# A hybrid decoder block on eight cores: the rotary tables built before the input normalisation, and the output projection taken column block by column block

## The chip, the cores and the metric

The kernel runs on all eight NeuronCores of one Trainium2 chip. The host gives each core half of the tokens of one of four sequences. The time is the device time of the slowest core in microseconds (us). In the rows PE is TensorE's matmuls, PEld its weight loads, DVE is VectorE, ACT ScalarE, POOL GpSimd, and SP the engine that issues every DMA of this kernel; SPq is its queue.

## The reference

```python
xn = rms_norm(h, norm_w[layer])
proj = xn @ w_in[layer]
q, k, v, z_attn, z_ssd, xbc, dt_raw, gate_logits = jnp.split(proj, split_idx, axis=-1)
q = partial_rope(q.reshape(grp), positions)      # cos/sin of positions * inv_freq
k = partial_rope(k.reshape(grp), positions)
attn = dilated_mixture_attention(q, k, v)
y_attn = (attn * silu(z_attn)) @ w_attn_br[layer]
y_ssd = ssd_mixer(xbc, z_ssd, ...) @ w_ssd_br[layer]
merged = gates[:, :, 0] * y_attn + gates[:, :, 1] * y_ssd
h = h + merged @ w_out[layer]
return rms_norm(h, final_norm_w)
```

Per core there are 2,048 tokens of context, of which the last 1,024 are put out. The model width is 2,048.

## The kernel before, in words

One stream of work per core, in this order.

**Input normalisation** (L269 to L293). Sixteen tiles of 128 tokens. SP loads x into one of two buffers, ACT squares and sums it (L278) and takes a root (L282), DVE scales (L280, L283, L284), PE transposes 16 pieces (L289), and DVE writes the result into `xnT` (L291), which holds 16 x 2,048 bf16 per partition.

**Rotary tables** (L315 to L351). After a barrier, at which every engine, SP too, waits for all earlier work, SP loads the positions, and 18 DVE operations on 32 partitions x 2,048 and two ACT sines make the tables `Stab` and `Ctab`.

**Attention** (four batches of heads), **SSD** (eight groups) and **gates**: projections from `xnT`, whose weights come by `load_w`. That helper loads two halves of 1 MB into two staging buffers `wst`, and DVE casts them (L227, or L230 with a scale) into one of two bf16 buffers `wbf`. It returns the current block and starts the next one of a recorded list, so one block is always prefetched. A matmul that uses a block waits for the cast of both its halves.

**Merge** (L781 to L803). The SSD result is reloaded into the memory of `xnT`; eight passes over blocks of 256 columns multiply it by `w_sb` (L264), scale and gate it (DVE L795, POOL L796), multiply the attention result by `w_ab`, gate it (DVE L802) and add both into `mT` (POOL L803).

**Output projection** (L806 to L834). All of `w_out` is loaded in 16 pieces of 1 MB through `wst` and cast into the memory of `xnT` (L813). Its first cast needs PE to be done with the SSD result. Then, for each of eight tiles of 128 tokens, PE makes 4 x 16 matmuls of 512 columns into four banks of PSUM (L821). DVE adds the x that SP has loaded (L824), ACT squares (L826) and takes a root (L828), DVE scales (L827, L829, L830), and SP writes the tile out.

The order on each engine and queue is the order in which the Python code calls it. Every engine works strictly in that order, and semaphore waits are derived from named keys: an operation waits for the last writer of each key it reads and for the readers and the writer of each key it writes. `Ctab`, `xnT`, `mT` and `accden` are such keys; one key stands for the whole tensor.

Of the kernel before, what the change touches and what calls it, by code (L numbers as in the profile page):

```python
# [6 lines left out]
F32 = mybir.dt.float32  # L7
BF16 = mybir.dt.bfloat16
I32 = mybir.dt.int32
AF = mybir.ActivationFunctionType  # L10
ALU = mybir.AluOpType

D = 2048
T = 2048
NB = T // 128
NO = 1024
KC = D // 128
# [4 lines left out]
TWO_PI = 2.0 * math.pi  # L22
# [100 lines left out]
def build(dbg=None, stop=None, wplan=None):  # L123
# [49 lines left out]
    def bank(i, n=1):  # L173
        return ps[:, i * 512:(i + n) * 512]

    def bkeys(i, n=1):
        return tuple("ps%d" % j for j in range(i, i + n))

    def carve(off, shape, dt):
        n = 1  # L180
        for s_ in shape[1:]:
            n *= s_
        assert shape[0] == 128
        if dt == F32:
            ap = arena[:, off // 2: off // 2 + 2 * n].bitcast(F32)
            nb = 4 * n
        elif dt == I32:
            ap = arena[:, off // 2: off // 2 + 2 * n].bitcast(I32)
            nb = 4 * n
        else:  # L190
            ap = arena[:, off // 2: off // 2 + n]
            nb = 2 * n
        assert off + nb <= ARENA_B, (off, nb)
        if len(shape) == 3:
            ap = ap.rearrange("p (a b) -> p a b", a=shape[1])
        elif len(shape) == 4:
            ap = ap.rearrange("p (a b c) -> p a b c", a=shape[1], b=shape[2])
        return ap
# [36 lines left out]
    def load_w(sname, r0, nkc, segs, scale_col=None):  # L235
        spec = (sname, r0, nkc, tuple(segs), scale_col)
        i = wstate["i"]
        wstate["i"] += 1
        if wplan is None:
            wrec.append(spec)  # L240
            return _issue_w(spec, i % 2)
        assert wplan[i] == spec, (i, wplan[i], spec)
        cur = wstate["ready"] if wstate["ready"] is not None else _issue_w(spec, i % 2)
        wstate["ready"] = _issue_w(wplan[i + 1], (i + 1) % 2) if i + 1 < len(wplan) else None
        return cur
# [8 lines left out]
    def proj_fm(wb, kb, ct, nkc_list, rhs_fn, rkey, tiles=(0, 1), b0=None, first=True, last=True):  # L254
# [12 lines left out]
                i += 1  # L267
        return bank(b0, 2), bkeys(b0 + tiles[0], len(tiles))

    xin_s = [carve(i * 8192, [128, D], F32) for i in range(2)]  # L270
    xsb_s = [carve(16384 + i * 4096, [128, D], BF16) for i in range(2)]
    nwT = cst[:, C_NWT:C_NWT + KC]
# [27 lines left out]
    def dbg_dump(name, ap2d, keys, dt):  # L300
        if dbg == name and not dbg_done[0]:
            dbg_done[0] = True
            shp = list(ap2d.shape)
            o = nc.dram_tensor("dbg", shp, dt, kind="ExternalOutput").ap()
            S.dma("sp", o, ap2d, reads=keys, sem="ddbg")
            raise _Stop()

    def phases():
# [5 lines left out]
        Kp = carve(24576, [128, 2, T], BF16)  # L314
        Vt = carve(32768, [128, 16, 256], BF16)  # L315
        zs_s = [carve(40960, [128, 2, NO], BF16), carve(75776, [128, 2, NO], BF16)]
        Ctab = carve(45056, [128, T], F32)
        Stab = carve(53248, [128, T], F32)
        qcs = carve(61440, [128, 2, 1024], BF16)
        PT = [carve(65536 + i * 1024, [128, 512], BF16) for i in range(2)]  # L320
        tmpf = carve(67584, [128, T], F32)

        posi = tmpf.bitcast(I32)
        S.dma("sp", posi[0:32, :], pos_d[:, :], writes=("tmpf",), sem="dconst")
        ang = Ctab
        S.op("dve", lambda: V.tensor_copy(out=ang[0:32, :], in_=posi[0:32, :]), reads=("tmpf",), writes=("Ctab",))
        S.op("dve", lambda: V.tensor_scalar(out=ang[0:32, :], in0=ang[0:32, :], scalar1=cst[0:32, C_INVF:C_INVF + 1], scalar2=1.0 / TWO_PI,
                                            op0=ALU.mult, op1=ALU.mult), reads=("Ctab", "cst"), writes=("Ctab",))

        def frac_sin(dst, dkey, shift):  # L330
            raise NotImplementedError

        u_ap = ang[0:32, :]
        tf = tmpf[0:32, :]
        ti = tmpf.bitcast(I32)[0:32, :]
        st_ap = Stab[0:32, :]
        for which in ("sin", "cos"):
            shift = 0.0 if which == "sin" else 0.25
            dst = st_ap if which == "sin" else u_ap
            dkey = "Stab" if which == "sin" else "Ctab"  # L340
            S.op("dve", lambda: V.tensor_scalar(out=dst, in0=u_ap, scalar1=shift, scalar2=None, op0=ALU.add), reads=("Ctab",), writes=(dkey,))
            S.op("dve", lambda: V.tensor_copy(out=ti, in_=dst), reads=(dkey,), writes=("tmpf",))
            qf = qcs.bitcast(F32) if False else None
            kf = kfull[0:32, 0:T]
            S.op("dve", lambda: V.tensor_copy(out=kf, in_=ti), reads=("tmpf",), writes=("accden",))
            S.op("dve", lambda: V.tensor_tensor(out=dst, in0=dst, in1=kf, op=ALU.subtract), reads=(dkey, "accden"), writes=(dkey,))
            S.op("dve", lambda: V.tensor_scalar(out=kf, in0=dst, scalar1=0.0, scalar2=None, op0=ALU.is_lt), reads=(dkey,), writes=("accden",))
            S.op("dve", lambda: V.tensor_tensor(out=dst, in0=dst, in1=kf, op=ALU.add), reads=(dkey, "accden"), writes=(dkey,))
            S.op("dve", lambda: V.tensor_scalar(out=kf, in0=dst, scalar1=1.0, scalar2=None, op0=ALU.is_ge), reads=(dkey,), writes=("accden",))
            S.op("dve", lambda: V.tensor_tensor(out=dst, in0=dst, in1=kf, op=ALU.subtract), reads=(dkey, "accden"), writes=(dkey,))  # L350
            S.op("act", lambda: A.activation(out=dst, in_=dst, func=AF.Sin, scale=-6.283184, bias=3.141592), reads=(dkey,), writes=(dkey,))  # L351
        dbg_dump("rope", Ctab[0:32, :], ("Ctab",), F32)
        dbg_dump("ropes", Stab[0:32, :], ("Stab",), F32)

        masks = cbf[:, C_MASK:C_MASK + 256]
        SCALE = 128.0 ** -0.5
# [412 lines left out]
        for tt2 in range(1):  # L769
# [33 lines left out]
                    S.op("pool", lambda: P.tensor_tensor(out=mT[:, dtile, :], in0=u1, in1=u2[ct], op=ALU.add), reads=("u1", "u2%d" % ct), writes=("mT",))  # L803
            if dbg == "merged" and tt2 == 0:
                dbg_dump("merged", mT[:, :, :].rearrange("p k t -> p (k t)"), ("mT",), BF16)
            for c256 in range(8):  # L806
                for h0 in range(0, 16, 8):
                    stg = wctr[0] % 2
                    wctr[0] += 1
                    ks = "wst%d" % stg  # L810
                    S.dma("sp", WST[stg][:, :, :], w_o[h0 * 128:(h0 + 8) * 128, c256 * 256:(c256 + 1) * 256].rearrange("(k p) c -> p k c", p=128),
                          writes=(ks,), sem="dw%d" % stg)
                    S.op("dve", lambda: V.tensor_copy(out=Wo_sb[:, h0:h0 + 8, c256 * 256:(c256 + 1) * 256], in_=WST[stg][:, :, :]), reads=(ks,), writes=("xnT",))  # L813
            for tb in range(8):
                tg = tb
                xr, kxr = xres[tb % 2], "xres%d" % (tb % 2)
                S.dma("sp", xr, x[(T - NO) + tg * 128:(T - NO) + (tg + 1) * 128, :], reads=(), writes=(kxr, "AT_sb"), sem="dx%d" % (tb % 2))
                b0 = 4 * (tb % 2)
                for n in range(4):
                    for kc in range(KC):  # L820
                        S.op("pe", lambda: PE.matmul(out=bank(b0 + n), lhsT=mT[:, kc, tb * 128:(tb + 1) * 128], rhs=Wo_sb[:, kc, n * 512:(n + 1) * 512],  # L821
                                                     start=(kc == 0), stop=(kc == KC - 1)),
                             reads=("mT", "xnT"), writes=bkeys(b0 + n), signal=(kc == KC - 1))
                S.op("dve", lambda: V.tensor_tensor(out=xr, in0=bank(b0, 4), in1=xr, op=ALU.add), reads=bkeys(b0, 4) + (kxr,), writes=(kxr,))  # L824
                ss2 = stat[:, 48:49]
                S.op("act", lambda: A.activation(out=obuf, in_=xr, func=AF.Square, accum_out=ss2), reads=(kxr,), writes=("obuf", "ss2"))  # L826
                S.op("dve", lambda: V.tensor_scalar(out=ss2, in0=ss2, scalar1=1.0 / D, scalar2=EPS, op0=ALU.mult, op1=ALU.add), reads=("ss2",), writes=("ss2",))  # L827
                S.op("act", lambda: A.activation(out=ss2, in_=ss2, func=AF.Sqrt), reads=("ss2",), writes=("ss2",))  # L828
                S.op("dve", lambda: V.reciprocal(out=ss2, in_=ss2), reads=("ss2",), writes=("ss2",))  # L829
                S.op("dve", lambda: V.scalar_tensor_tensor(out=obuf, in0=xr, scalar=ss2, in1=fnw_b, op0=ALU.mult, op1=ALU.mult),  # L830
                     reads=(kxr, "ss2", "fnw_b", "obuf"), writes=("obuf",))
                S.dma("sp", out[tg * 128:(tg + 1) * 128, :], obuf, reads=("obuf",), sem="dout")
# [72 lines left out]
```

How the kernel before makes its waits and increments, by code:

```python
    def _wait(self, e, deps):  # L50
        best = {}
        for (s, v) in deps:
            if s == "Epe" and e == "pe":
                continue
            if v > best.get(s, 0):
                best[s] = v
        for s, v in best.items():
            if self.seen[e].get(s, 0) >= v:
                continue
            assert v <= self.cnt[s], (e, s, v, self.cnt[s])
            self.eng[e].wait_ge(self.sems[s], v)
            self.seen[e][s] = v
# [19 lines left out]
    def op(self, e, fn, reads=(), writes=(), signal=True):  # L82
        pr = tuple(k for k in reads if k.startswith("ps"))
        if pr:
            reads = tuple(k for k in reads if not k.startswith("ps"))
            writes = tuple(writes) + pr
        self._wait(e, self._deps(reads, writes))
        ins = fn()
        s = "E" + e
        if signal:
            self.cnt[s] += 1
            ins.then_inc(self.sems[s], 1)
            d = (s, self.cnt[s])
        else:
            d = (s, self.cnt[s] + 1)
        self._record(d, reads, writes)
        return ins
# [10 lines left out]
    def barrier(self):  # L108
        for e in self.ENG:
            for s, v in self.cnt.items():
                if v > 0 and s != "E" + e and self.seen[e].get(s, 0) < v:
                    self.eng[e].wait_ge(self.sems[s], v)
                    self.seen[e][s] = v
        self.lastw = {}
        self.readers = {}
# [1 line left out]
    def finish(self):  # L117
        for s, v in self.cnt.items():
            if not s.startswith("E") and v > 0:
                self.eng["sp"].wait_ge(self.sems[s], v)
```

## Time and profile before

| | us |
|---|---|
| median of 3 runs | 4682.98 |
| the three runs | 4901.18, 4682.98, 4616.06 |
| the profiled execution, its own time | 4534.65 |
| span of its slowest core (core 6) | 4533.5 |
| spans of the eight cores | 4513.2 to 4533.5 |

The page's first part gives the busy time of each engine over the whole span, the fourth the chain of waits that ended last. Starts in the timeline are us from the start of the span. All rows of the profile below are of core 6.

### The profile page before, as it was taken

Reading aid. Unit: us, or ns where it says so; the run is one execution under the profiler, and the core shown is the slowest. Engines: PE = TensorE matmul, PEld = TensorE weight load, DVE = VectorE, ACT = ScalarE, POOL = GpSimd, SP = SyncE. Lnnn points to the kernel's source line nnn. Section 1 sums busy time; section 2 is a strip of 40 time slices with the busy share of each in tenths; the row PEclk is TensorE's granted clock in tenths of the full one; section 3 lists DMA queues with packets and bytes.
Section 4 is the critical chain, followed back from the end, with each engine's and each line's share of the span. In section 5 each row is a group of like instructions: output and inputs, shape, how many; then the busy total and the mean of one; then the engine's idle time right before and its main releaser. Section 6 shows DMA issues by size and latency. Waiting matters only on the chain.

```text
span 4533.5 us, 43836 instructions; the slowest of 8 cores (4513.2 to 4533.5 us)
## 1 busy us (share of the span) xinstructions
PE 3016.6 (67%) x16696; PEld 1594.4 (35%) x16696; DVE 1760.7 (39%) x1601; ACT 1042.5 (23%) x1192; POOL 616.5 (14%) x476
## 2 busy tenths in 40 slices
PE   2688888888879358367367376475485484459947
PEld 2355554555545125124124134133133143124423
DVE  5523334323334434434334334334334344325533
ACT  3122222221214124123123223232232232200001
POOL 0000000000000320310311311311202302313300
PEclk9988889899889579578578687587687696679979
DMA  4321223122212022022022021021021021055553
GB/s 154 96 74 56 79 80 93 58 73 79 73 58 85 3 72 75 4 71 75 9 72 69 22 72 56 28 65 56 29 66 55 29 83 38 31 183 167 168 175 139
DMA packets 310352, 336.69 MB, mean 74 GB/s; under 512 B 8800, under 2 KB 295520, under 8 KB 305888
## 3 DMA queue, kind: packets, MB, share of 16 engines
q1 hardware_dynamic: 310144, 333.87, 23.8%
q8 instruction: 136, 2.23, 0.2%
q14 instruction: 72, 0.59, 0.0%
HBM read 306.58 MB, written 27.26 MB: 74 GB/s over the span
## 4 chain that ended last, share of the span: by engine, by line
PE 50%; DVE 19%; issue 10%; ACT 8%; POOL 7%; DMA 5%; DVEq 0%; SPq 0%; POOLq 0%; ACTq 0%
PE ps L264 28%; PE ps L471 6%; PE ps L602 5%; DVE arena L557 4%; POOL arena L663 3%; DVE arena L655 3%; DVE arena L643 2%; POOL arena L685 2%; PE ps L660 2%; POOL arena L634 2%; ACT arena L662 1%; ACT arena L566 1%; DMA arena<-x 1%; PE ps L640 1%; DVE arena L494 1%
## 5 line engine op out<-in xcount | busy, mean ns | idle before, releaser
L264 PE MATMUL ps<-xnT,wbf 128*128 128x512 bf16 x7424 | 1795.7, 406 | 167.6 <-DVE arena L643 52.7
L264 PEld LDWEIGHTS ps<-xnT,wbf 128*128 128x128 bf16 x7424 | 755.0, 103 | 1195.3 <-issue 453.9
L557 DVE SCALAR_TENSOR_TENSOR arena<-arena,cst_s 128x2048 f32<-128x2048 f32 x144 | 338.6, 2351 | 343.4 <-ACT arena L554 333.1
L634 POOL TENSOR_TENSOR arena<-arena 128x512 bf16<-128x512 bf16 x128 | 133.7, 1044 | 2443.7 <-DVE arena L623 2443.7
L227 DVE CAST wbf<-wst 128x2048 bf16<-128x2048 f32 (+1 forms) x202 | 248.5, 1230 | 293.3 <-DMA wst<-w_in 212.6
L471 PE MATMUL ps<-wbf,xnT 128*128 128x256 bf16 x2368 | 263.2, 273 | 0.0
L471 PEld LDWEIGHTS ps<-wbf,xnT 128*128 128x128 bf16 x2368 | 250.7, 123 | 16.5 <-issue 10.2
L602 PE MATMUL ps<-wbf,xnT 128*128 128x256 bf16 x2048 | 238.2, 282 | 24.3 <-ACT arena L566 24.3
L669 PE MATMUL ps<-arena 128*128 128x64 bf16 x512 | 37.5, 237 | 304.4 <-POOL arena L663 304.4
L663 POOL TENSOR_TENSOR arena<-arena 128x1024 bf16<-128x1024 f32 x64 | 149.6, 2338 | 563.1 <-ACT arena L662 563.1
L602 PEld LDWEIGHTS ps<-wbf,xnT 128*128 128x128 bf16 x2048 | 206.5, 101 | 55.1 <-issue 25.4
L660 PE MATMUL ps<-arena,cbf 128*128 128x512 bf16 x256 | 104.1, 500 | 163.2 <-DVE arena L655 163.2
L692 PE MATMUL ps<-cbf,arena 128*128 128x128 bf16 x256 | 36.2, 292 | 263.2 <-DVE arena L686 263.2
L373 DVE TENSOR_TENSOR arena<-ps,arena 32x1024 bf16<-32x1024 f32 (+1 forms) x72 | 78.7, 1093 | 336.6 <-ACT arena L372 288.2
L679 DVE TENSOR_TENSOR arena<-ps,arena 128x512 f32<-128x512 f32 x64 | 44.2, 691 | 423.9 <-PE ps L678 423.9
L640 PE MATMUL ps<-arena 128*128 128x512 bf16 x120 | 72.5, 604 | 190.7 <-POOL arena L634 190.7
L383 ACT ACTIVATE arena<-ps 32x1024 bf16<-32x1024 f32 (+1 forms) x72 | 66.1, 917 | 444.5 <-PE ps L381 444.5
L559 ACT ACTIVATE arena<-arena 128x2048 bf16<-128x2048 f32 x48 | 91.7, 1911 | 299.1 <-DVE arena L557 299.0
L662 ACT ACTIVATE arena<-ps 128x1024 f32<-128x1024 f32 x64 | 65.5, 1023 | 398.5 <-PE ps L660 398.1
L821 PE MATMUL ps<-xnT,arena 128*128 128x512 bf16 x512 | 113.5, 386 | 60.7 <-DVE xnT L813 60.7
L655 DVE TENSOR_TENSOR arena<-cbf,arena 128x1024 bf16<-128x1024 bf16 x128 | 153.7, 1242 | 0.0
L669 PEld LDWEIGHTS ps<-arena 128*128 128x128 bf16 x512 | 29.1, 124 | 349.4 <-issue 349.4
(134 smaller groups left out, 3008.9 us busy)
## 6 DMA issues: line engine op xcount, KB each, us to landing
wst<-w_in SPq DMA_DIRECT2D x176, 1024.0 KB, 7.5
wst<-w_sb SPq DMA_DIRECT2D x32, 1024.0 KB, 6.3
arena<-x SPq DMA_DIRECT2D x24, 1024.0 KB, 6.4
wst<-w_in SPq DMA_DIRECT2D x32, 512.0 KB, 4.3
wst<-w_o SPq DMA_DIRECT2D x16, 1024.0 KB, 6.4
Gd<-arena SPq DMA_DIRECT2D x64, 128.0 KB, 1.7
YGT<-arena SPq DMA_DIRECT2D x16, 512.0 KB, 3.0
xnT<-YGT SPq DMA_DIRECT2D x4, 2048.0 KB, 10.7
```

The lines of the kernel that those rows point to most:

```text
L227: S.op("dve", lambda: V.tensor_copy(out=wb[:, h0:h0 + n, 0:c], in_=WST[st][:, 0:n, 0:c]), reads=(ks,), writes=(kb,))
L264: S.op("pe", lambda: PE.matmul(out=bank(b0 + tt), lhsT=wb_[:, kc, ct * 128:(ct + 1) * 128], rhs=rhs_fn(koff + kc, tt), start=(first and i ...
L471: S.op("pe", lambda: PE.matmul(out=oap, lhsT=xnT[:, kc, t0:t0 + d * 127 + 1:d], rhs=wb[:, kc, 0:256], start=(kc == 0), stop=(kc == KC - 1) ...
L557: S.op("dve", lambda: V.scalar_tensor_tensor(out=cacc, in0=xraw[:, k:k + T], scalar=cst[:, C_CW + cti * 4 + k:C_CW + cti * 4 + k + 1], in1 ...
L602: S.op("pe", lambda: PE.matmul(out=bank(bz)[:, ci * 256:(ci + 1) * 256], lhsT=xnT[:, kc, c * 128:(c + 1) * 128], rhs=wb[:, kc, 0:256], sta ...
L634: S.op("pool", lambda: P.tensor_tensor(out=xdtd2[c % 3].rearrange("p (j q) -> p j q", j=8), in0=xs3_of(c), in1=dtv[:, 3, c8].unsqueeze(2). ...
L640: S.op("pe", lambda: PE.matmul(out=bank(1), lhsT=B_tm[:, c, :], rhs=xdtd2[c % 3], start=True, stop=True), reads=("B_tm", "xdtd%d" % (c % 3 ...
L655: S.op("dve", lambda: V.tensor_tensor(out=daU[:, hl, :, :], in0=U_b.unsqueeze(1).to_broadcast([128, 8, 128]), in1=dahl[:, hl, c8].unsqueez ...
L660: S.op("pe", lambda: PE.matmul(out=bank(5 + half), lhsT=SL_b, rhs=daU[:, hl, half * 4:(half + 1) * 4, :], start=(hl == 0), stop=(hl == 1)) ...
L662: S.op("act", lambda: A.activation(out=Dexp, in_=bank(5, 2).rearrange("p (j l) -> p j l", j=8), func=AF.Exp), reads=bkeys(5, 2), writes=(" ...
L663: S.op("pool", lambda: P.tensor_tensor(out=MT, in0=Dexp, in1=CBm.unsqueeze(1).to_broadcast([128, 8, 128]), op=ALU.mult), reads=("Dexp", "C ...
L821: S.op("pe", lambda: PE.matmul(out=bank(b0 + n), lhsT=mT[:, kc, tb * 128:(tb + 1) * 128], rhs=Wo_sb[:, kc, n * 512:(n + 1) * 512], start=( ...
```

## The change

Two edits. The rotary tables are built ahead of the input normalisation instead of behind it and behind the barrier; their scratch memory moves from the attention's accumulator to a piece that the normalisation does not use, and the position load has a semaphore of its own. The output projection no longer gathers `w_out` in `xnT`: it goes through `load_w` like every other weight, in eight blocks of 256 columns. For each block PE makes 8 x 16 matmuls of 256 columns with the token tiles of `mT` as the stationary operand, and ACT copies each result of 128 x 256 as float32 into `hacc`, which takes the memory of `xnT`. The eight tiles of residual and final norm come after all blocks and read `hacc`.

```diff
@@ after proj_fm, ahead of the input normalisation
+    Ctab = carve(45056, [128, T], F32)
+    Stab = carve(53248, [128, T], F32)
+    tmpf = carve(67584, [128, T], F32)
+    kscr = carve(24576, [128, T], F32)
+    posi = tmpf.bitcast(I32)
+    S.dma("sp", posi[0:32, :], pos_d[:, :], writes=("tmpf",), sem="dpos")
...
+    for which in ("sin", "cos"):
...
+        kf = kscr[0:32, :]
+        S.op("dve", lambda: V.tensor_copy(out=kf, in_=ti), reads=("tmpf",), writes=("Kp",))
...
+        S.op("act", lambda: A.activation(out=dst, in_=dst, func=AF.Sin, scale=-6.283184, bias=3.141592), reads=(dkey,), writes=(dkey,))
@@ phases(), behind the barrier
-        S.dma("sp", posi[0:32, :], pos_d[:, :], writes=("tmpf",), sem="dconst")
...
-        for which in ("sin", "cos"):
...
@@ output projection
+            hacc = xnT[:, :, :].rearrange("p k t -> p (k t)").bitcast(F32).rearrange("p (b d) -> p b d", b=8)
+            oq = 0
             for c256 in range(8):
-                for h0 in range(0, 16, 8):
-                    stg = wctr[0] % 2
-                    wctr[0] += 1
-                    ks = "wst%d" % stg
-                    S.dma("sp", WST[stg][:, :, :], w_o[h0 * 128:(h0 + 8) * 128, c256 * 256:(c256 + 1) * 256].rearrange("(k p) c -> p k c", p=128),
-                          writes=(ks,), sem="dw%d" % stg)
-                    S.op("dve", lambda: V.tensor_copy(out=Wo_sb[:, h0:h0 + 8, c256 * 256:(c256 + 1) * 256], in_=WST[stg][:, :, :]), reads=(ks,), writes=("xnT",))
+                wo, ko = load_w("w_o", 0, 16, [(c256 * 256, 256)])
+                for tb in range(8):
+                    pb = 4 + (oq % 4)
+                    oq += 1
+                    for kc in range(KC):
+                        S.op("pe", lambda: PE.matmul(out=bank(pb)[:, 0:256], lhsT=mT[:, kc, tb * 128:(tb + 1) * 128], rhs=wo[:, kc, 0:256],
+                                                     start=(kc == 0), stop=(kc == KC - 1)),
+                             reads=("mT", ko), writes=bkeys(pb), signal=(kc == KC - 1))
+                    S.op("act", lambda: A.activation(out=hacc[:, tb, c256 * 256:(c256 + 1) * 256], in_=bank(pb)[:, 0:256], func=AF.Copy),
+                         reads=bkeys(pb), writes=("xnT",))
             for tb in range(8):
                 tg = tb
                 xr, kxr = xres[tb % 2], "xres%d" % (tb % 2)
                 S.dma("sp", xr, x[(T - NO) + tg * 128:(T - NO) + (tg + 1) * 128, :], reads=(), writes=(kxr, "AT_sb"), sem="dx%d" % (tb % 2))
-                b0 = 4 * (tb % 2)
-                for n in range(4):
-                    for kc in range(KC):
-                        S.op("pe", lambda: PE.matmul(out=bank(b0 + n), lhsT=mT[:, kc, tb * 128:(tb + 1) * 128], rhs=Wo_sb[:, kc, n * 512:(n + 1) * 512],
-                                                     start=(kc == 0), stop=(kc == KC - 1)),
-                             reads=("mT", "xnT"), writes=bkeys(b0 + n), signal=(kc == KC - 1))
-                S.op("dve", lambda: V.tensor_tensor(out=xr, in0=bank(b0, 4), in1=xr, op=ALU.add), reads=bkeys(b0, 4) + (kxr,), writes=(kxr,))
+                S.op("dve", lambda: V.tensor_tensor(out=xr, in0=hacc[:, tb, :], in1=xr, op=ALU.add), reads=("xnT", kxr), writes=(kxr,))
```

The first place is the start of SP's queue, in the difference between the two programs (minus is before).

```order
@@ -1,5 +1,5 @@
 L102 DMA cst_s<-cst 128x1280
+L102 DMA arena<-pos 32x2048
 L102 DMA arena<-x 128x2048 x16
-L102 DMA arena<-pos 32x2048
 L102 DMA wst<-w_in 128x8x256 x24
```

The position load moves ahead of the sixteen loads of x; the weight loads stay behind the barrier.

The second place is the start of ACT's stream in the changed program, with its waits. L302 is the sine, L313 the square of the normalisation and L317 its root (L351, L278 and L282 before).

```order
1 L302 ACTIVATE arena<-arena 32x2048 [waits prog_dve]
2 L313 ACTIVATE arena,stat<-arena 128x2048 [waits dx0]
3 L317 ACTIVATE stat<-stat 128x1 [waits prog_dve]
4 L313 ACTIVATE arena,stat<-arena 128x2048 [waits dx1]
5 L317 ACTIVATE stat<-stat 128x1 [waits prog_dve]
```

Both sines (one row stands for the two) now stand ahead of the first square, on DVE likewise all 18 operations of the tables ahead of the first tile.

The third place is the end of DVE's stream in the changed program, from the last pass of the merge. L823 to L829 are the final norm's operations (L824 to L830 before).

```order
1104 L795 TENSOR_TENSOR arena<-ps,arena 128x1024 x2
1105 L227 CAST wbf<-wst 128x2048 x2
1106 L802 TENSOR_TENSOR arena<-ps,arena 128x1024 x2
1107 L227 CAST wbf<-wst 128x2048 x14
1108 L823 TENSOR_TENSOR arena<-xnT,arena 128x2048
1109 L826 TENSOR_SCALAR stat<-stat 128x1
1110 L828 RECIPROCAL stat<-stat 128x1
1111 L829 SCALAR_TENSOR_TENSOR arena<-arena,stat 128x2048
```

Two of the sixteen casts of `w_out` move ahead of the last L802 pair, where before all sixteen (L813) stood behind it. On ACT 64 copies of 128 x 256 (L817) now stand ahead of the first square of the final norm.

## Rows read from the trace of the kernel before

**Rows 1.** The page: shares of the chain that ended last, by engine.

```profile
PE 50%; DVE 19%; issue 10%; ACT 8%; POOL 7%; DMA 5%; DVEq 0%; SPq 0%; POOLq 0%; ACTq 0%
```

**Rows 2.** Timeline from 0: start us, length us, engine, operation, idle before.

```profile
8.07 0.17 DVE L203 MEMSET ones_f<- 128x128 f32 x1
10.52 1.28 ACT L278 ACT_TABLE_LOAD   x1 [10.52 <-DMA arena<-x]
11.81 1.91 ACT L278 ACTIVATE arena<-arena 128x2048 bf16<-128x2048 f32 x1
13.92 0.15 DVE L280 TENSOR_SCALAR stat<-stat 128x1 f32<-128x1 f32 x1 [5.68 <-ACT arena L278]
```

**Rows 3.** Timeline from the last tile of the normalisation to the first projection.

```profile
115.22 2.29 DVE L291 TENSOR_TENSOR xnT<-ps,cst_s 128x2048 bf16<-128x2048 bf16 x1 [2.12 <-PE ps L289]
117.74 0.34 SPq L102 DMA_DIRECT2D arena<-pos  x1
122.01 1.22 DVE L326 CAST arena<-arena 32x2048 f32<-32x2048 int32 x1 [4.51 <-DMA arena<-pos]
...
152.21 2.54 DVE L227 CAST wbf<-wst 128x2048 bf16<-128x2048 f32 x2
152.38 1.91 ACT L351 ACTIVATE arena<-arena 32x2048 f32<-32x2048 f32 x1 [10.73 <-DVE arena L350]
...
154.90 29.91 PE L264 MATMUL ps<-xnT,wbf 128*128 128x512 bf16 x128 [39.79 <-DVE wbf L227]
```

**Rows 4.** Timeline: a later cast that waits for its weight load.

```profile
165.20 1.23 DVE L227 CAST wbf<-wst 128x2048 bf16<-128x2048 f32 x1 [1.56 <-DMA wst<-w_in]
```

**Rows 5.** Timeline of the output projection's loads, casts and first matmul.

```profile
4337.22 4.49 DVE L813 CAST xnT<-wst 128x2048 bf16<-128x2048 f32 x2
4337.50 3.12 POOL L803 TENSOR_TENSOR arena<-arena 128x1024 bf16<-128x1024 f32 x1 [1.60 <-DVE arena L802]
...
4394.77 1.23 DVE L813 CAST xnT<-wst 128x2048 bf16<-128x2048 f32 x1 [1.88 <-DMA wst<-w_o]
4396.15 113.54 PE L821 MATMUL ps<-xnT,arena 128*128 128x512 bf16 x512 [60.67 <-DVE xnT L813]
```

**Rows 6.** The chain of waits from 4396: start us, us, what.

```profile
4396.15 16.86 PE ps L821 x64
4413.10 2.30 DVE arena L824
...
4421.37 6.86 DMA arena<-x
4428.39 2.30 DVE arena L824
...
4521.44 2.30 DVE arena L824
```

**Rows 7.** SP's waits from 4396: us in total, times, longest us.

```profile
SPq L61 <- DVE arena L830: 133.2, 8, 31.1
```

**Rows 8.** Timeline: two runs of matmuls with 256 moving columns.

```profile
225.71 21.19 PE L471 MATMUL ps<-wbf,xnT 128*128 128x256 bf16 x192
1438.82 29.77 PE L602 MATMUL ps<-wbf,xnT 128*128 128x256 bf16 x256 [3.04 <-ACT arena L566]
```

**Rows 9.** Line L471, 200 to 247: shortest, median, longest weight load in ns.

```profile
L471 PEld LDWEIGHTS ps<-wbf,xnT x256: 142/143/168, 217.6 to 246.5; 128*128 128x128 bf16 x128
```

**Rows 10.** Windows: length, busy us of each engine (instructions), granted clock, DMA share, GB/s.

```profile
4335.00:4396.00 61.00, 0.48 (x3) 0.00 (x0) 22.71 (x17) 0.00 (x0) 4.02 (x2) 0.55 0.86 257
4396.00:4425.00 29.00, 28.85 (x121) 12.48 (x122) 4.96 (x4) 2.21 (x3) 0.00 (x0) 0.90 0.13 41
4425.00:4455.00 30.00, 30.00 (x141) 13.62 (x140) 9.92 (x8) 4.41 (x6) 0.00 (x0) 1.00 0.37 135
```

**Rows 11.** Groups by shape from 262 to 445: count, busy us, mean ns.

```profile
L481 ACT ACTIVATE arena<-ps 128x256 bf16<-128x256 f32 x3 | 1.1, 383 | 6.5 <-PE ps L471 6.4
```

**Rows 12.** Spans and mean granted clock over the whole execution.

```profile
core 6: 4533.5 us, clock 0.809
```

More of the change, by code:

```diff
@@ L268, in proj_fm, with frac_sin @@
         return bank(b0, 2), bkeys(b0 + tiles[0], len(tiles))
+    Ctab = carve(45056, [128, T], F32)
[4 more added lines that the diff above has]
+    S.dma("sp", posi[0:32, :], pos_d[:, :], writes=("tmpf",), sem="dpos")
+    ang = Ctab
+    S.op("dve", lambda: V.tensor_copy(out=ang[0:32, :], in_=posi[0:32, :]), reads=("tmpf",), writes=("Ctab",))
+    S.op("dve", lambda: V.tensor_scalar(out=ang[0:32, :], in0=ang[0:32, :], scalar1=cst[0:32, C_INVF:C_INVF + 1], scalar2=1.0 / TWO_PI,
+                                        op0=ALU.mult, op1=ALU.mult), reads=("Ctab", "cst"), writes=("Ctab",))
+    def frac_sin(dst, dkey, shift):
+        raise NotImplementedError
+    u_ap = ang[0:32, :]
+    tf = tmpf[0:32, :]
+    ti = tmpf.bitcast(I32)[0:32, :]
+    st_ap = Stab[0:32, :]
+    for which in ("sin", "cos"):
+        shift = 0.0 if which == "sin" else 0.25
+        dst = st_ap if which == "sin" else u_ap
+        dkey = "Stab" if which == "sin" else "Ctab"
+        S.op("dve", lambda: V.tensor_scalar(out=dst, in0=u_ap, scalar1=shift, scalar2=None, op0=ALU.add), reads=("Ctab",), writes=(dkey,))
+        S.op("dve", lambda: V.tensor_copy(out=ti, in_=dst), reads=(dkey,), writes=("tmpf",))
+        qf = qcs.bitcast(F32) if False else None
+        kf = kscr[0:32, :]
+        S.op("dve", lambda: V.tensor_copy(out=kf, in_=ti), reads=("tmpf",), writes=("Kp",))
+        S.op("dve", lambda: V.tensor_tensor(out=dst, in0=dst, in1=kf, op=ALU.subtract), reads=(dkey, "Kp"), writes=(dkey,))
+        S.op("dve", lambda: V.tensor_scalar(out=kf, in0=dst, scalar1=0.0, scalar2=None, op0=ALU.is_lt), reads=(dkey,), writes=("Kp",))
+        S.op("dve", lambda: V.tensor_tensor(out=dst, in0=dst, in1=kf, op=ALU.add), reads=(dkey, "Kp"), writes=(dkey,))
+        S.op("dve", lambda: V.tensor_scalar(out=kf, in0=dst, scalar1=1.0, scalar2=None, op0=ALU.is_ge), reads=(dkey,), writes=("Kp",))
+        S.op("dve", lambda: V.tensor_tensor(out=dst, in0=dst, in1=kf, op=ALU.subtract), reads=(dkey, "Kp"), writes=(dkey,))
+        S.op("act", lambda: A.activation(out=dst, in_=dst, func=AF.Sin, scale=-6.283184, bias=3.141592), reads=(dkey,), writes=(dkey,))
     xin_s = [carve(i * 8192, [128, D], F32) for i in range(2)]
@@ L316, in phases @@
         zs_s = [carve(40960, [128, 2, NO], BF16), carve(75776, [128, 2, NO], BF16)]
-        Ctab = carve(45056, [128, T], F32)
-        Stab = carve(53248, [128, T], F32)
         qcs = carve(61440, [128, 2, 1024], BF16)
         PT = [carve(65536 + i * 1024, [128, 512], BF16) for i in range(2)]
-        tmpf = carve(67584, [128, T], F32)
-        posi = tmpf.bitcast(I32)
-        S.dma("sp", posi[0:32, :], pos_d[:, :], writes=("tmpf",), sem="dconst")
-        ang = Ctab
-        S.op("dve", lambda: V.tensor_copy(out=ang[0:32, :], in_=posi[0:32, :]), reads=("tmpf",), writes=("Ctab",))
@@ L327, in phases @@
[L327 to L336, printed above, removed]
-        for which in ("sin", "cos"):
[L338 to L351, printed above, removed]
@@ L352, in phases @@
-        dbg_dump("rope", Ctab[0:32, :], ("Ctab",), F32)
-        dbg_dump("ropes", Stab[0:32, :], ("Stab",), F32)
         masks = cbf[:, C_MASK:C_MASK + 256]
```

## The prediction

> **What bounds the kernel now.** I read the chain of waits first [rows 1]: TensorE holds half of it, DVE a fifth. Such shares average over stages with different limits, so I read the two stages that the change touches in the timeline, each to the end of its last wait. Everything between them is left as it is and is taken at its measured length.
>
> The first stage ends when the first projection starts. The last tile of the normalisation ends on DVE at 115.22 + 2.29 = 117.51; SP passes the barrier and issues the position load at 117.74 and, right behind it, the first two weight halves. DVE works on the tables from 122.01 until its first weight cast at 152.21, and PE starts at 154.90 after 39.79 us of idle [rows 3]. What to see there: those casts wait for nothing. The weights landed while the tables were being made, so the tables hide the weight load.
>
> The second stage is the output projection. PE is idle for 60.67 us until the last of sixteen casts, because `w_out` is loaded only then; the casts follow each other by (4394.77 - 4337.22) / 15 = 3.84 us, with the DMA engines 0.86 busy [rows 5, 10]. From then on PE needs 113.54 us. But the chain does not run through PE after the first tile: it is x load, L824, square, root, scale, write-out, next x load [rows 6]. SP issues a tile's write-out ahead of the next x load, the write-out waits for L830, and so no x load overlaps the arithmetic of the tile before (SP waited 133.2 us for L830, eight times [rows 7]). From L824 of the first tile to that of the eighth it is 4521.44 - 4413.10 = 108.34 us, 15.48 us a tile, and 12.06 more to the end of the span. PE's 14.2 us a tile fit below that: matmuls and norm run side by side today.
>
> **The tables, moved ahead.** The 18 DVE operations and two sines are the same. On DVE they start when the positions land. The earliest is the end of the memsets, 8.24; with x0, issued behind them, squared from 10.52 [rows 2], I take 9.0, and 10.5 as the other bound. The work runs 152.21 - 122.01 = 30.2 us [rows 3], to 39.2. ACT then has the last sine (1.91 [rows 3]) ahead of its first square in its queue (1.91, its sum to the next DVE operation 13.92 - 11.81 = 2.11 [rows 2]): 39.3 + 1.9 + 2.1 = 43.3 against 13.92. The sine also makes ACT reload its table before the root, 1.28 [rows 2], in the open (bounds: none, or two). The normalisation so ends 29.4 + 1.3 = 30.7 us later, at 148.2. Its own pace is not touched: a serial loop of DVE, ACT and PE, with two x tiles waiting already.
>
> Now the cover is gone. The weight halves are issued behind the same barrier, at 148.4, with nothing left for DVE to do. Nearest rows: staging came free at about 152.21 + 1.27 = 153.48, and the cast of the pair's second half began at 165.20 [rows 3, 4], 11.7 us later, its second half having been issued 1.3 us after the first. So 10.4 to 11.7; I take 11.2, then a cast of 1.23 and 0.14 to PE: 161.0. **PE starts at 161.0 instead of 154.9: +6.1 us**, between +4 and +9. The early start saves only DVE's idle time before 13.92 and the position load; the weight load that comes into the open costs more.
>
> **The projection, streamed.** The first block is prefetched under the last pass of the merge, where before the first pieces were already loading as well. Its two casts (2.5 us) go ahead of the L802 pair, where earlier passes had a pair of longer casts in the same slot. PE now waits for `mT` only: POOL's last addition ends at 4337.50 + 3.12 = 4340.62 [rows 5]. PE so starts at 4340.7 instead of 4396.15: 55.4 us won.
>
> Each later block of two halves takes 2 x 3.84 = 7.7 us to load against the 14 us that PE spends on a block, and one block is always ahead, so I cost the loads, the casts and the 64 copies of ACT (0.38 us each [rows 11], one every 1.8 us) at nothing. If that cover failed, a block would take 7.7 instead of 14, which still hides it.
>
> The matmuls go from 512 of 512 columns to 1,024 of 256. Rows with that shape: 21.19 / 192 = 110.4 ns and 29.77 / 256 = 116.3 ns [rows 8]. I take the first: the second started after a stretch at lower clock. 1,024 x 110.4 = 113.0 us. After its idle stretch (granted clock 0.55) PE made the first 64 matmuls in 16.86 where 64 later ones take 14.2: 2.7 us lost, with a granted 0.90 in that window and 1.00 in the next [rows 6, 10]. I add the same. PE ends at 4340.7 + 113.0 + 2.7 = 4456.4.
>
> Here the order takes the gain back. Every column block holds a part of every token, and the first L824 now reads `hacc`, which is complete only after the last block. Copy 0.38 and handing over 0.2: it starts at 4457.0 instead of 4413.10. The eight tiles of norm, which ran beside PE, all lie behind it, and their pace was not PE's but that of the x loads [rows 6, 7], which do not change: 108.34 + 12.06 = 120.4 us as before. **+43.9 us**, between +40 (no slow start, `mT` a little earlier) and +50 (116.3 ns a matmul).
>
> Sum: 6.1 + 43.9 = **+50.0 us**. The profiled execution's own time of 4534.65 becomes 4584.7, or 1.1% more; by the bounds 4579 to 4594. The median of the three runs shown, 4682.98, stands 3.3% above that execution. The clock and waits above are those of an undisturbed execution, and nothing in the change scales with the rest, so I add the same 50 us: 4733.
>
> **A rule on the clock.** All eight cores run dense matmuls, and in the window from 4425 the granted clock is 1.00 [rows 10]; the sum goes by that. The Trainium skill (TensorE: Matmul & The Clock Gate, Part 1: The HAM clock gate) says that a peak-current limiter takes a die to 13/16 of the clock once three of its cores run dense matmuls. It speaks against this change, which runs 113 us densely with no load wait ahead of it. By the measured rows its condition was met before and the clock did not fall, so the trace disagrees here.
>
> **Rivals.**
>
> Lower clock in the long stretch. Before, a 60 us rest came ahead of it; after, it follows the merge within 5 us. The nearest row to a long average is the mean granted clock of the whole execution, 0.809 [rows 12]: 113.0 / 0.809 = 139.7, 26.7 more, 4611 on the profiled execution. Chance 0.08. The skill's limiter, named above, would come out beside this.
>
> Exposed weight loads, the slower side. The change doubles the stationary loads from 512 to 1,024, each now covered by half as many columns. In the group at 110.4 ns a load took 143 ns [rows 9], longer than the spacing: they overlap. If `mT` as stationary operand broke that overlap, a pair would take up to 143 + 110 = 253 ns, 146 us more, 4731. It decides for slower by 2% (91 us on this execution) from 41 us more, which is 150 ns a pair. For it: the number of loads, and L602 at 116. Against: both rows of the shape run overlapped, with `xnT` stationary in the same layout. Chance 0.08.
>
> The norm at its own pace. If the x loads ran ahead, a tile would cost its 15.48 less the load of 6.86 and its issue: seven times about 7, 48 us less, some 4537, no change. SP's queue still alternates write-out and load in the same order, so 0.08.
>
> The gain is kept. The normalisation absorbs the tables (37 us less before the first projection) and the norm overlaps the blocks (55 us): 92 us, 4442, just 2% faster. One key for all of `hacc` and the orders on DVE and ACT forbid both; 0.02.
>
> The streaming not taking place, with PE starting at 4396 as before, would need the prefetched block to be late by 55 us against a pace of 3.84 us a piece: 0.02.
>
> **How the numbers follow.** My case has 0.72. What a measurement of this kernel can tell from no change is about 2%, 94 us on the median. My case, most of the clock rival, the norm rival and the last one lie within it; with a little on both sides for the spread of the runs: faster 0.04, same 0.81, slower 0.15. The predicted time is 4733. The case's own bounds there are +44 to +59, 4727 to 4742, but the runs shown spread from 4616 to 4901, and the profiled one took 4535; a median of three can fall well to either side. The range takes in the profiled level with the change, 4585, and at the top the exposed loads or half of the way to the slowest run: 4585 to 4850.
>
> **What would show it.** Right: tables on DVE from about 9 to 39, DVE waiting some 10 us on a `w_in` load before the first cast, PE starting near 161; 1,024 matmuls in about 116 us from near 4347 in the shifted time; after them a stretch of 120 us without PE, with eight L823 about 15.5 us apart, each waiting for an x load. Wrong: normalisation tiles further apart than before, a granted clock clearly below 1.00 in the long stretch, matmuls at 130 ns or more, or L823 closer together than 15 us.

## The result, and the profile after

| | before | changed |
|---|---|---|
| median of 10 runs, us | 4680.63 | 4600.67 |
| lowest and highest | 4532.36, 4901.18 | 4587.07, 4869.69 |
| ratio, changed to before | | 1.0126, 95% interval 1.0101 to 1.0150 |

The changed kernel is about 1.3% slower. Differences below 2% count as none here, so this is no difference. Some executions (seven of the ten before, four of the ten changed, and the profiled one of the changed kernel on cores 0 to 3) show a lower granted clock on one or both dies and take longer; the ratio leaves them out, while the two plain medians contain them and so say the opposite. On the 4534.65 us of the profiled execution before, the ratio stands for +57 us (interval +46 to +68); +50 was forecast.

The rows below are of core 6, like those before. The spans and the mean granted clock:

```profile
core 2: 4687.2 us, clock 0.777
core 6: 4578.7 us, clock 0.808
```

First the start of the program, from the timeline of core 6 (start, length, engine, idle before). It answers to [rows 2, 3].

```profile
9.42 1.22 DVE L277 CAST arena<-arena 32x2048 f32<-32x2048 int32 x1 [1.05 <-DMA arena<-pos]
...
37.06 2.28 DVE L301 TENSOR_TENSOR arena<-arena 32x2048 f32<-32x2048 f32 x1
39.43 1.91 ACT L302 ACTIVATE arena<-arena 32x2048 f32<-32x2048 f32 x1 [10.37 <-DVE arena L301]
43.33 0.15 DVE L315 TENSOR_SCALAR stat<-stat 128x1 f32<-128x1 f32 x1 [4.00 <-ACT arena L313]
43.57 1.28 ACT L317 ACT_TABLE_LOAD   x1 [0.34 <-DVE stat L315]
...
145.88 2.29 DVE L326 TENSOR_TENSOR xnT<-ps,cst_s 128x2048 bf16<-128x2048 bf16 x1 [2.12 <-PE ps L324]
157.70 1.23 DVE L227 CAST wbf<-wst 128x2048 bf16<-128x2048 f32 x1 [9.53 <-DMA wst<-w_in]
160.45 1.23 DVE L227 CAST wbf<-wst 128x2048 bf16<-128x2048 f32 x1 [1.53 <-DMA wst<-w_in]
161.82 28.47 PE L264 MATMUL ps<-xnT,wbf 128*128 128x512 bf16 x118 [16.05 <-DVE wbf L227]
```

The first DVE operation of a tile stands at 43.33 instead of 13.92, one table reload follows, and the normalisation ends at 148.17 instead of 117.51, 30.7 us later. Then DVE waits 9.53 us for a weight load, a wait for which [rows 3] have no counterpart. PE starts at 161.82 instead of 154.90. PE's own idle time there has shrunk from 39.79 to 16.05 us, and still it starts later: most of that idle time now lies ahead of the first transposes, while the tables are made.

Then the end: the chain of waits on core 6. It answers to [rows 5, 6].

```profile
4341.00 3.13 POOL arena L803
4344.13 0.35 issue
4344.48 114.12 PE ps L814 x1024
4458.68 0.39 ACT xnT L817
...
4459.24 2.30 DVE arena L823
4461.62 2.01 ACT arena L825 x2
...
4464.62 2.36 DVE arena L829
...
4467.50 7.06 DMA arena<-x
4474.66 2.30 DVE arena L823
...
4566.63 2.30 DVE arena L823
```

PE starts 0.35 us behind the end of POOL's last addition; before, it started 4396.15 - 4340.62 = 55.5 us behind it. After its last matmul come eight tiles of norm, (4566.63 - 4459.24) / 7 = 15.34 us apart, each through an x load of 7 us. In the windows of the same core (length, busy us of each engine, granted clock, DMA share, GB/s), PE's stretch runs at a granted clock of 0.92 in its first 30 us and of 1.00 after, and the last 120 us hold 0.59 us of PE:

```profile
4344.00:4374.00 30.00, 29.52 (x251) 25.57 (x252) 3.66 (x3) 5.76 (x15) 0.12 (x1) 0.92 0.43 140
4374.00:4404.00 30.00, 30.00 (x277) 26.89 (x276) 6.11 (x5) 6.53 (x17) 0.00 (x0) 1.00 0.44 141
4404.00:4458.00 54.00, 54.00 (x498) 48.40 (x496) 6.16 (x6) 11.90 (x31) 0.00 (x0) 1.00 0.31 98
4458.00:4578.00 120.00, 0.59 (x6) 0.28 (x3) 39.68 (x32) 18.02 (x25) 0.00 (x0) 0.51 0.38 131
```

### The profile page after: what moved, and what is told of

Its sections match the earlier page's. It is cut to its first block, busy times and chain, and to the rows that moved or that the text cites. A ratio compares the mean times of both kernels' runs of the same rounds, so it can differ in the third digit from the quotient of the medians.

```text
span 4732.1 us, 45107 instructions; the slowest of 8 cores (4570.9 to 4732.1 us)
## 1 busy us (share of the span) xinstructions
PE 3191.0 (67%) x17208; PEld 1708.8 (36%) x17208; DVE 1762.5 (37%) x1601; ACT 1068.6 (23%) x1257; POOL 617.3 (13%) x476
## 4 chain that ended last, share of the span: by engine, by line
PE 55%; DVE 17%; issue 9%; ACT 7%; POOL 7%; DMA 4%; DVEq 0%; SPq 0%; POOLq 0%; ACTq 0%
PE ps L264 31%; PE ps L471 7%; PE ps L602 5%; POOL arena L663 3%; DVE arena L557 3%; DVE arena L655 3%; PE ps L814 2%; DVE arena L643 2%; POOL arena L685 2%; PE ps L660 2%; POOL arena L634 1%; ACT arena L662 1%; PE ps L640 1%; ACT arena L566 1%; DVE arena L494 1%
## 5 line engine op out<-in xcount | busy, mean ns | idle before, releaser
L264 PE MATMUL ps<-xnT,wbf 128*128 128x512 bf16 x7424 | 1896.8, 423 | 143.6 <-DVE arena L643 52.7
L264 PEld LDWEIGHTS ps<-xnT,wbf 128*128 128x128 bf16 x7424 | 777.6, 106 | 1248.1 <-issue 754.5
L227 DVE CAST wbf<-wst 128x2048 bf16<-128x2048 f32 (+1 forms) x218 | 271.8, 1247 | 371.0 <-DMA wst<-w_in 230.3
L471 PE MATMUL ps<-wbf,xnT 128*128 128x256 bf16 x2368 | 315.1, 306 | 0.0
L471 PEld LDWEIGHTS ps<-wbf,xnT 128*128 128x128 bf16 x2368 | 281.9, 126 | 38.3 <-issue 12.4
L602 PE MATMUL ps<-wbf,xnT 128*128 128x256 bf16 x2048 | 238.2, 282 | 24.5 <-ACT arena L566 24.5
L602 PEld LDWEIGHTS ps<-wbf,xnT 128*128 128x128 bf16 x2048 | 206.5, 101 | 55.4 <-issue 25.7
L431 DVE TENSOR_TENSOR arena<-arena,ps 128x512 f32<-128x512 f32 x64 | 56.4, 881 | 258.8 <-PE ps L423 258.8
## 6 DMA issues: line engine op xcount, KB each, us to landing
xnT<-YGT SPq DMA_DIRECT2D x4, 2048.0 KB, 10.7
```

What stands on the lines that cost most here:

```text
L227: S.op("dve", lambda: V.tensor_copy(out=wb[:, h0:h0 + n, 0:c], in_=WST[st][:, 0:n, 0:c]), reads=(ks,), writes=(kb,))
L264: S.op("pe", lambda: PE.matmul(out=bank(b0 + tt), lhsT=wb_[:, kc, ct * 128:(ct + 1) * 128], rhs=rhs_fn(koff + kc, tt), start=(first and i ...
L471: S.op("pe", lambda: PE.matmul(out=oap, lhsT=xnT[:, kc, t0:t0 + d * 127 + 1:d], rhs=wb[:, kc, 0:256], start=(kc == 0), stop=(kc == KC - 1) ...
L602: S.op("pe", lambda: PE.matmul(out=bank(bz)[:, ci * 256:(ci + 1) * 256], lhsT=xnT[:, kc, c * 128:(c + 1) * 128], rhs=wb[:, kc, 0:256], sta ...
```

## The experiments

The first four ran on one chip beside one set of runs of the kernel before, the last four on another chip beside another set. Core means below are over all eight cores of a profiled execution, unless a core is named. The points measured are PE's start of the first projection (before: 154.6 in the mean) and the start of POOL's last addition of the merge (before: 4331.7).

### The tables ahead, alone

```diff
+ tables ahead of the normalisation (as in the change)
  output projection as before: w_out gathered in xnT, L821 with 512 columns
```

> The first half of the change alone: tables ahead of the normalisation, output projection as before. Theory (the tables' own DVE work costs the same in either place, and its former place hid the first weight load): PE starts its first projection near 161 us instead of 155, with DVE idle about 10 us for the weights, and the whole is 6 us slower (+4 to +9, 0.1%). Rival A (moving them ahead gains, since DVE is idle at the start): about 30 us faster. Rival B (all of the change's extra time beyond 44 us comes from here): +10 us or more.

Measured: ratio 0.9999 (0.9973 to 1.0026), so at most 12 us either way. That cannot show 6 us; the trace can. PE starts at 159.2 in the mean of the cores, 4.6 later, from 156.6 to 162.3. The timeline of core 3, one of the early ones:

```profile
143.47 2.29 DVE L326 TENSOR_TENSOR xnT<-ps,cst_s 128x2048 bf16<-128x2048 bf16 x1 [2.12 <-PE ps L324]
152.55 1.23 DVE L227 CAST wbf<-wst 128x2048 bf16<-128x2048 f32 x1 [6.79 <-DMA wst<-w_in]
...
156.68 13.68 PE L264 MATMUL ps<-xnT,wbf 128*128 128x512 bf16 x54 [13.31 <-DVE wbf L227]
```

The wait on the load is there, 6.79 us here and 9.57 on core 6: how much the change loses at the start depends on how fast two weight halves arrive. Rival A, a gain of 30 us, is out. Rival B is out as a delay of the start; in the whole time, +10 us still lies in the interval.

### The streaming, alone

```diff
  tables behind the barrier, as before
+ w_out through load_w, 8 blocks x 8 tiles x 16 matmuls of 256 columns, norm behind them (as in the change)
```

> The second half alone: tables behind the barrier as before, w_out streamed in column blocks. Theory: PE starts the projection near 4341 us, ends it about 116 us later, and the eight norm tiles follow with 15.3 to 15.5 us each; the whole is 44 us slower (+40 to +50), about 1.0%. Rival A (PE bound by exposed weight loads): matmuls spaced 130 ns or more, +60 us or more. Rival B (the measured difference beyond 50 us lies in the stages between, which the change does not touch): this kernel differs from before by 44 us only in the last stage, yet its stages up to 4300 us run later too.

Measured: ratio 1.0094 (1.0076 to 1.0112), on 4543 us +43 us (+35 to +51). The chain of core 7:

```profile
4343.91 3.13 POOL arena L803
4347.39 113.92 PE ps L814 x1024
4461.96 2.30 DVE arena L823
```

113.92 / 1024 = 111 ns a matmul: rival A is out. POOL's last addition starts at 4336.4 in the mean, 4.7 us later than before. A part of that belongs to the change: the two casts of the first block of `w_out` now stand ahead of the last L802 pair. The timeline of core 0, first before, then here:

```profile
4327.43 1.23 DVE L795 TENSOR_TENSOR arena<-ps,arena 128x1024 f32<-128x1024 f32 x1 [5.68 <-PE ps L264]
4330.88 1.23 DVE L802 TENSOR_TENSOR arena<-ps,arena 128x1024 f32<-128x1024 f32 x1 [2.23 <-PE ps L264]
```

```profile
4322.62 1.23 DVE L795 TENSOR_TENSOR arena<-ps,arena 128x1024 f32<-128x1024 f32 x1 [5.68 <-PE ps L264]
4323.76 4.28 DVE L227 CAST wbf<-wst 128x2048 bf16<-128x2048 f32 x2
4327.97 1.21 DVE L802 TENSOR_TENSOR arena<-ps,arena 128x1024 f32<-128x1024 f32 x1
```

DVE's wait for PE was 2.23 us long; the casts in its place take 4.28 us, and L802 starts 5.35 us behind L795 instead of 3.45. On all eight cores POOL's last addition starts 10.97 or 10.98 us behind the start of PE's last 32 matmuls of the merge, and 9.09 or 9.10 us before: the change costs 1.9 us here, for which the prediction has no term.

The rest is scatter. From PE's first projection to its last 32 matmuls of the merge all kernels of this study do the same work; the mean over the cores is 4168.0 us before, 4170.4 here, and 4167.8 to 4171.9 in the nine profiles (without the changed kernel's first one). Rival B's sign is seen at 2.4 us, within these 4.

### The changed kernel, next x load ahead of the write-out

```diff
-                S.dma("sp", xr, x[... tg * 128 ...], writes=(kxr, "AT_sb"), sem="dx%d" % (tb % 2))
+                if tb == 0:
+                    S.dma("sp", xr, x[T - NO:T - NO + 128, :], writes=(kxr, "AT_sb"), sem="dx0")
+                if tb < 7:
+                    S.dma("sp", xres[(tb + 1) % 2], x[... (tg + 1) * 128 ...], writes=("xres%d" % ((tb + 1) % 2),), sem=...)
...
                 S.dma("sp", out[tg * 128:(tg + 1) * 128, :], obuf, reads=("obuf",), sem="dout")
```

> The changed kernel, with one edit in the final norm: the x load of the next tile is issued ahead of this tile's write-out. Theory (the pace of the tiles is set by an x load that stands behind the write-out in SP's queue): the load disappears from the chain, the next thing in it is the write-out of the single output buffer, which the next tile's square waits for; the tiles come about 10.5 us apart instead of 15.4, so 7 x 5 = 35 us less than the changed kernel: +15 to +22 us against before. If the arithmetic alone were left: 8 us apart and 50 us less. Rival (the tiles are paced by DMA bandwidth or by the arithmetic): spacing stays above 14 us, and the time stays at +50 us or more.

Measured: ratio 1.0035 (1.0022 to 1.0048), +16 us, where the changed kernel beside other runs of before has +44 (below). The start of the chain of core 6:

```profile
4463.49 2.30 DVE arena L827
4465.88 2.01 ACT arena L829 x2
...
4468.87 2.36 DVE arena L833
4471.30 5.84 DMA out<-arena
4477.23 2.01 ACT arena L829 x2
...
```

The x load has left the chain, and what comes next is the write-out of the one output buffer, as expected. The tiles lie 9.7 to 10.7 us apart on the eight cores instead of 15.1 to 15.7. Seven times 5 us makes 35. Against the kernel before, +16 us is 41 less than the changed kernel's +57 in its first comparison and 28 less than its +44 in the second. So the order of two rows in SP's queue set the pace, and neither the arithmetic nor the bandwidth did.

### The changed kernel, first weights early

```diff
+        if tb == NB - 1 and wplan is not None:
+            (the two halves of the first weight block into wst0, wst1, issued behind the last x load)
...
+    wstate["ready"] = _issue_w(wplan[0], 0)      # only the two casts, ahead of the barrier
```

> The changed kernel, with the first two weight halves issued behind the last x load instead of behind the barrier, and their casts right behind the normalisation. Theory (the change uncovered this weight load): PE starts its first projection near 151 us instead of 161 to 162, 10 us less than the changed kernel, so +40 to +47 us against before. Rival (the start is paced by something else, such as the barrier or the tables): PE starts at 160 or later and nothing is gained.

Measured: ratio 1.0088 (1.0067 to 1.0110), +40 us. PE starts at 150.1 in the mean, 9.8 us earlier than in the changed kernel (159.9). The timeline of core 6, first SP's queue, then DVE and PE:

```profile
128.63 31.48 SPq L102 DMA_DIRECT2D wst<-w_in  x6
```

```profile
143.50 2.29 DVE L339 TENSOR_TENSOR xnT<-ps,cst_s 128x2048 bf16<-128x2048 bf16 x1 [2.12 <-PE ps L337]
145.71 2.55 DVE L233 CAST wbf<-wst 128x2048 bf16<-128x2048 f32 x2
```

```profile
149.50 10.86 PE L270 MATMUL ps<-xnT,wbf 128*128 128x512 bf16 x39 [6.10 <-issue]
```

Both casts follow the last tile without a wait. The uncovered load was the cost. In the whole time the 10 us are not resolved from the changed kernel's own runs, since the intervals overlap.

### The kernel before, first weights early

```diff
+        if tb == NB - 1: (the same two loads behind the last x load; casts where they were)
```

> The kernel before, with only the first two weight halves issued ahead of the barrier; their casts stay behind the tables. Theory (before the change the tables hide this load entirely): no difference, 0 us within 3. In the changed kernel the same edit moved the first projection forward by about 10 us. Rival (the load was not hidden): several us faster.

Measured: ratio 0.9996 (0.9976 to 1.0016). PE starts at 154.6 in the mean, as before. On core 4 the load is issued at 100.87, 17.8 us earlier than before, and the casts still stand at the end of the tables:

```profile
149.67 2.28 DVE L363 TENSOR_TENSOR arena<-arena 32x2048 f32<-32x2048 f32 x1
151.88 2.54 DVE L233 CAST wbf<-wst 128x2048 bf16<-128x2048 f32 x2
```

The same two loads early are worth nothing here and 9.8 us in the changed kernel. (There the casts moved across the barrier too; the wait of 9.53 us ahead of them is what went.) That is the cover, shown from both sides.

### The changed kernel again

No edit.

> The changed kernel itself, on the same chip as the three below. Theory: 6 us from the start and 44 us from the end, +50 us against before (+1.1%). Rival (something in the stages between costs more): +57 us, as first measured, with the last addition of the merge (POOL) more than 6 us later than before in the mean over the cores.

Measured: ratio 1.0096 (1.0068 to 1.0125), +44 us (+31 to +57). PE starts at 159.9 in the mean (+5.3). POOL's last addition starts at 4341.0, +9.3 against the first profile of before, +7.3 against that of the kernel before with weights early. Less the 5.3 of the start and the 1.9 of the two casts, 2.1 and 0.1 us are left, within the scatter of the untouched middle. The two ratios of the same kernel, 1.0126 and 1.0096, overlap; +50 lies in both intervals.

### The tables in the gaps

```diff
+    for every tile, between the scale (L284) and the wait for the transposes:
+        if tabq:
+            tabq.pop(0)()          # one of the table operations on DVE
+    first weights early, casts ahead of the barrier; the two sines behind it
```

> The kernel before, with the 18 table operations spread one per tile into the time in which DVE waits for PE's transposes, the two sines behind the barrier, and the first weights issued and cast ahead of the barrier. Output projection as before. Theory (what costs is the tables' length in DVE's order, wherever they stand as a block): six of the operations are 0.2 to 0.4 us longer than the wait that they fill, the tiles stay about 6.5 to 6.7 us apart, and PE starts its first projection near 124 us instead of 155: 30 us faster. Rival (the tables cost by their number, not their place): PE starts at 145 or later.

Measured: ratio 0.9916 (0.9887 to 0.9946), 38 us faster. PE starts at 121.7 in the mean, 32.9 us earlier. From the timeline of DVE on core 1:

```profile
100.54 1.29 DVE L324 TENSOR_SCALAR arena<-arena,stat 128x2048 bf16<-128x2048 f32 x1
101.74 2.27 DVE L297 TENSOR_TENSOR arena<-arena 32x2048 f32<-32x2048 f32 x1
103.95 2.29 DVE L333 TENSOR_TENSOR xnT<-ps,cst_s 128x2048 bf16<-128x2048 bf16 x1
...
108.17 1.21 DVE L298 TENSOR_SCALAR arena<-arena 32x2048 f32<-32x2048 f32 x1
110.37 2.29 DVE L333 TENSOR_TENSOR xnT<-ps,cst_s 128x2048 bf16<-128x2048 bf16 x1 [1.00 <-PE ps L331]
```

A short operation leaves 1.00 us of the wait for PE, a long one fills it. The tiles stay 6.42 us apart. The last tile stands 1.0 us later than before in the mean of the cores (two of the 18 operations stand ahead of the first tile), where the block of tables took 30 us in either place. The 32.9 us hold more than the block: the 4.5 us that DVE waited for the position load [rows 3] are gone as well, and the early weights kept their load covered.

### Streaming with the residual in place

```diff
+                S.dma("sp", hacc[:, :, c * 256:(c + 1) * 256], xsrc[:, :, c * 256:(c + 1) * 256], writes=("h%d" % c,), ...)   # x, per block
...
-                    S.op("act", lambda: A.activation(out=hacc[...], in_=bank(pb)[:, 0:256], func=AF.Copy), ...)
+                    S.op("dve", lambda: V.tensor_tensor(out=hs, in0=bank(pb)[:, 0:256], in1=hs, op=ALU.add), ...)
+                    S.op("act", lambda: A.activation(out=sqs[oq % 2], in_=hs, func=AF.Square, accum_out=hsq[:, tb * 8 + c256:tb * 8 + c256 + 1]), ...)
...
+            one reduction, root and reciprocal for all eight tiles; per tile one scaling into one of two buffers and its write-out
```

> Tables in the gaps as in the kernel above, and w_out streamed in column blocks as in the change, but x is loaded into hacc itself, block by block, DVE adds the matmul results to it, ACT squares each 128 x 256 piece while PE works, and after the last block there are only one root for all tiles, eight scalings of 2.35 us and eight write-outs. Theory (the change's loss is the norm chain behind the last block): after PE's last matmul about 40 us remain instead of 120, set by eight writes of 1 MB at 3.9 to 4.5 us each; PE ends the projection at about its time in the change less 36; in all 70 us faster than before (4465 to 4480). Rival (the additions on DVE beside the casts hold up PE through its four banks): PE's stretch of 1,024 matmuls is longer than 125 us, and the gain is under 55 us.

The tables stand in the gaps as in the kernel above.

Measured: ratio 0.9848 (0.9778 to 0.9918), 69 us faster than before (37 to 101), on two runs only; the lowest time is 4459.43 against 4538.11. It is the fastest kernel of this study. The chain of core 2:

```profile
4312.14 114.81 PE ps L836 x1024
...
4427.04 0.44 DVE xnT L841
...
4429.57 2.36 DVE arena L851
4432.00 4.01 DMA out<-arena
4436.10 2.36 DVE arena L851
```

After PE's last matmul 31 us are left instead of 120 (40 were expected; the two buffers bring two tiles per 6.6 us). PE's stretch is 114.81 us, so DVE's additions do not hold it up.

## Why the prediction was right

**The tables.** The step held in all parts. Start on DVE 9.42 (9.0 said), last tile 30.7 us later (30.7 said), a wait for the weight load of 9.53 us (about 10 said), PE at 161.82 (161.0 said). The mean over the cores is 5.3 us in the second profile of the changed kernel and 4.6 with the tables alone (6.1 said), since on half of the cores the halves land 3 to 4 us sooner. Two experiments show the cause: loading early is worth 9.8 us in the changed kernel and nothing in the one before.

**The projection's start and run.** PE starts 0.35 us behind POOL's last addition (0.1 said), runs 114.12 us (115.7 said; 111 ns a matmul with the slow start). One term was missing: the two casts put that addition 1.9 us later, and the prediction named them without a price. The exposed weight loads are out.

**The lower clock.** On core 6 the granted clock is 0.92 in the first 30 us and 1.00 after, and all eight cores of the second profile show 1.00 from 4370 to 4420. But cores 2 and 3 of the first profile ran the same stretch at a lower one. Core 2, its timeline and a window:

```profile
4431.16 136.15 PE L814 MATMUL ps<-wbf,arena 128*128 128x256 bf16 x1024 [5.90 <-POOL arena L803]
```

```profile
4490.00:4520.00 30.00, 30.00 (x231) 24.85 (x229) 4.91 (x4) 5.47 (x15) 0.00 (x0) 0.81 0.32 103
```

At 0.81 the stretch takes 22 us more; the rival said 26.7. Cores 0 and 1 of the same die show 1.00 in theirs, from 4520 on (114.69 us on core 0). So the rival's mechanism exists, on two cores of this profile, and the +50 holds where it is absent. The limiter of the Trainium skill's page (TensorE: Matmul & The Clock Gate, Part 1: The HAM clock gate) did not act on core 6, in a stretch of 84 us at 1.00; the 0.81 of cores 2 and 3 agrees with its 13/16. What brings it on there and not on the others is open.

**The norm behind the blocks.** From POOL's last addition to the first addition of the residual there are 4459.24 - 4341.00 = 118.2 us; before they were 4413.10 - 4337.50 = 75.6 [rows 5, 6]. That is +42.6 (43.9 said), with the 1.9 us of the casts not in it, since they lie ahead of that addition. The rest takes 119.5 us (120.4 said). The pace was ascribed to the x load behind the write-out, and moving that one row took 5 us off each tile. The rival in which it would go by itself was rightly given little; its size, 48 us, was too large, because the single output buffer is next in the chain.

**The sum.** The streaming alone measured +43 (44 said), the whole +57 and +44 in two comparisons (50 said). Of the difference of the first comparison, 7 us, the casts are 1.9; the rest is of the size of the scatter of the untouched stages and of the interval, and which of it belongs to the change is open.

The absolute time did not come out. 4733 was named, the median is 4600.67, 132 us less. The forecast added its 50 us to a median of three runs that stood 3.3% above the profiled execution before; the changed kernel's median stands 1.5% above that execution, and no step of the prediction says on which level a median falls. It lies in the range because the range reached down to the profiled level with the change, 4585. What the traces bear out is the +50 and its two parts, not the 4733.

## What to carry to other kernels

Before a block of setup is moved, look for what it hides: here 30 us of table building covered a 10 us weight load, and the block cost its full length wherever it stood as a block, but 1 us when cut up and put into waits of its own engine. The opposite happened to two casts that were moved into such a wait and took 4.28 us against its 2.23: they cost 1.9 us. A loop order that lets the matmuls start early can put everything that needs a complete row behind the last of them; price that tail by what paces it, and look for the row in the DMA queue that does. Then the loads, additions and squares can be cut by the same blocks as the matmuls.

## What the hardware showed beyond that

Two weight halves of 1 MB issued together reached their second cast after 10 to 12 us on cores of the same execution (147.11 to 156.85 on core 5, 148.44 to 160.45 on core 6). A latency taken from one core is worth no more than that.

A float32 addition of 32 x 2,048 (2.27 us) between DVE's scale and its wait for PE did not lengthen a tile, although the wait it replaced was 2.12 us long: in the rows above it begins 0.09 us before the scale's recorded end (100.54 + 1.29) and ends 0.06 us behind the start of L333. Recorded spans of neighbours on DVE overlap by that much, so they cannot simply be added.

The pair of casts that took 4.28 us in the merge stood beside a POOL addition of 2.91 us (L796, 4324.05); alone, a pair took 2.54 us [rows 3] and the addition 2.12 (4328.86 on core 0 before). The traces show both longer together; the cause is not shown.
